# Inputs laid out by features on the host, and the first modulation and projection in quarters of the features

**Trace summary.** The page is one execution under the profiler, slowest core; times in us unless marked ns, Lnnn a source line. Parts: engine busy times, 40 slices in busy tenths (PEclk is TensorE's granted clock), DMA queues, the critical chain, the costliest instruction groups (busy, mean ns, idle before and its releaser), DMA issues.

```text
span 1150.3 us, 14163 instructions
## 1 busy us (share of the span) xinstructions
PE 1105.8 (96%) x5770; PEld 493.7 (43%) x5770; DVE 413.9 (36%) x849; ACT 191.2 (17%) x387; POOL 21.6 (2%) x54
## 2 busy tenths in 40 slices
PE   7999999999999999999999998999999999999996
PEld 5777778743333333333333333333333333333332
DVE  3156553353333333333333334333333333333325
ACT  2162224321111111111111111111111111111112
POOL 1101100000000000000000000000000000000001
PEclk9999999999999999999999998999999999999998
DMA  9987977989999999999999999999999999999994
GB/s 350 410 325 288 375 233 279 410 316 407 430 411 428 427 426 435 429 431 432 429 431 433 432 430 435 424 426 436 427 432 434 426 433 433 428 436 430 430 425 178
DMA packets 33535, 461.03 MB, mean 401 GB/s; under 512 B 5876, under 2 KB 6848, under 8 KB 12584
## 3 DMA queue, kind: packets, MB, share of 16 engines
q1 hardware_dynamic: 27280, 449.65, 93.0%
q0 software_dynamic: 2688, 9.47, 2.3%
q10 hardware_dynamic: 3512, 1.14, 0.5%
HBM read 455.60 MB, written 4.65 MB: 400 GB/s over the span
## 4 chain that ended last, share of the span: by engine, by line
PE 78%; DMA 19%; DVE 1%; ACT 1%; issue 0%; ACTq 0%; SPq 0%; DVEq 0%
PE bank L1455 30%; DMA ring<-in_w_up 18%; PE bank L1511 15%; PE bank L1109 9%; PE bank L1496 5%; PE bank L1428 4%; PE bank L1340 3%; PE bank L1473 3%; PE bank L1054 1%; PE bank L1437 1%; DMA ring<-in_gn_gla 1%; PE bank L1484 1%; PE bank L1035 1%; PE bank L1190 1%; PE bank L1303 1%; PE bank L1221 0%
## 5 line engine op out<-in xcount | busy, mean ns | idle before, releaser
L1455 PE MATMUL bank<-ring,arena 128*64 128x512 f32 x2016 | 445.8, 594 | 21.8 <-DMA ring<-in_w_up 21.8
L1455 PEld LDWEIGHTS bank<-ring,arena 128*64 128x64 f32 x2016 | 140.7, 137 | 317.4 <-issue 282.9
L1511 PE MATMUL bank<-ring,arena 128*64 128x512 f32 x992 | 219.7, 595 | 0.0
L1511 PEld LDWEIGHTS bank<-ring,arena 128*64 128x64 f32 x992 | 68.6, 137 | 129.5 <-issue 129.4
L1109 PE MATMUL bank<-arena,ring 128*128 128x264 f32 x448 | 105.6, 390 | 0.8 <-DVE arena L1730 0.8
L2091 DVE COPY arena<-bank 128x512 f32<-128x512 f32 x32 | 22.1, 692 | 196.0 <-PE bank L1455 196.0
L908 ACT ACTIVATE arena<-bank 128x512 f32<-128x512 f32 x32 | 19.1, 598 | 440.2 <-PE bank L1455 440.2
L1109 PEld LDWEIGHTS bank<-arena,ring 128*128 128x128 f32 x448 | 83.1, 190 | 18.1 <-issue 4.5
L2145 DVE TENSOR_TENSOR arena<-bank,arena 128x512 f32<-128x512 f32 x32 | 22.1, 691 | 189.4 <-PE bank L1511 189.4
L2140 DVE TENSOR_TENSOR arena<-arena,bank 128x512 f32<-128x512 f32 x128 | 79.1, 679 | 3.8 <-PE bank L1496 3.8
L1496 PE MATMUL bank<-arena,gpickT 64*128 64x512 f32 x248 | 78.7, 628 | 0.0
(11 more groups left out here) (340 smaller groups left out, 681.4 us busy)
## 6 DMA issues: line engine op xcount, KB each, us to landing
ring<-in_w_up SPq DMA_DIRECT2D x46, 4096.0 KB, 30.5
ring<-in_w_down SPq DMA_DIRECT2D x22, 4096.0 KB, 28.1
ring<-in_w_up SPq DMA_DIRECT2D x33, 2048.0 KB, 14.7
ring<-in_w_down SPq DMA_DIRECT2D x17, 2048.0 KB, 15.3
ring<-in_w_ada SPq DMA_DIRECT2D x24, 1024.0 KB, 9.6
ring<-in_w_in SPq DMA_DIRECT2D x14, 1024.0 KB, 12.0
ring<-in_w_o SPq DMA_DIRECT2D x4, 1024.0 KB, 8.2
arena<-in_w_up SPq DMA_DIRECT2D x5, 512.0 KB, 18.7
```

What stands on the lines that cost most here:

```text
L1455: last = mm(bank[64 * half:64 * half + 64, b, :], xe[:, par, k % 4, k // 4, :], src[:, 512 * half:512 * half + 512], start=(k == 0), stop= ...
L1511: last = mm(bank[64 * half:64 * half + 64, b, :], acts[:, k, :], src[:, 512 * half:512 * half + 512], start=(k == 0), stop=(k == KT - 1))
```

**Timings so far.**

- time, median of 3 runs: 1152.74 us (1152.52 to 1154.73)
- time of the profiled execution: 1152.03 us
- its span: 1150.3 us
- PE busy: 1105.8 us (96%)
- DVE / ACT busy: 413.9 us (36%) / 191.2 us (17%)
- DMA: 461.03 MB, mean 401 GB/s
- mean granted clock of TensorE: 0.993
- chain that ended last, by engine: PE 78%, DMA 19%, DVE 1%, ACT 1%

**Computes.**

```python
mod = (silu(c) @ w_ada + b_ada)[:, None, :]
sh1, sc1, g1, sh2, sc2, g2 = jnp.split(mod, 6, axis=-1)
h = rms_norm(x, norm1_g) * (1.0 + sc1) + sh1
o, s_hg_new, s_gl_new = token_mixers(h, ...)     # begins with proj = h @ w_in
x = x + g1 * o
h = rms_norm(x, norm2_g) * (1.0 + sc2) + sh2
x = x + g2 * moe_ffn(h, ...)                     # 32 experts, 12 MB of weights each
```

**Change tried.** On the host, x, the conditions, the small vectors and the up biases are laid out with features on the partitions, so that each comes by plain transfers and the transposes on TensorE are gone. The sum of squares of x, which ScalarE took along the rows, is now eight matmuls of the squared tiles with a matrix of ones. The first modulation and HF go in quarters: two blocks of w_ada, copy, transpose, modulation of two feature tiles, while HF works on the two tiles before. Each of HF's two blocks of w_in is loaded in two halves, the second one behind two or four more blocks of w_ada. The up biases are loaded after the first modulation and are waited for only ahead of the experts.

```diff
-FRONT = ([("ada", 0, k) for k in range(5)] + [("in", 1, 0)]
-         + [("ada", 0, k) for k in range(5, 8)] + [("in", 1, 1)]
+FRONT = ([("ada", 0, 0), ("ada", 0, 1), ("in", 1, 0)] + [("ada", 0, k) for k in range(2, 6)] + [("in", 1, 1)]
+         + [("ada", 0, 6), ("ada", 0, 7)]
          + [("in", c, s) for c in (0, 2) for s in range(2)]
...
-MIDDLE = ([("bup",)] + [("proj", HF, i) for i in range(4)]
+MIDDLE = ([("proj", HF, i) for i in range(4)]
...
-            sp.dma_start(xraw[:, 0, :], a["x_prompt"][0, 0:P, :]).then_inc(sem("x_in"), 16)
-            sp.dma_start(xraw[:, 1, :], a["x_prompt"][0, P:TP, :]).then_inc(sem("x_rest"), 16)
-            sp.dma_start(xraw[0:TS, 2, :], a["x_sample"][:, 0, :]).then_inc(sem("x_rest"), 16)
+            for half, name in enumerate(("x_in", "x_rest")):
+                own = slice(4 * T * half, 4 * T * half + 4 * T)
+                sp.dma_start(r_x[:, own], a["x"][:, own]).then_inc(sem(name), 16)
...
-                sp.dma_start(ring[:, slot, :], src).then_inc(sem(f"slot{slot}"), 16)
+                if (kind, c) == ("in", HF):
+                    sp.dma_start(ring[:, slot, 0:1024], src[:, 0:1024]).then_inc(sem("half_in"), 16)
+                else:
+                    sp.dma_start(ring[:, slot, :], src).then_inc(sem(f"slot{slot}"), 16)
+                if (kind, c) == ("ada", 0) and s % 4 == 3:
+                    rest = FRONT_SLOT[FRONT_AT[("in", HF, s // 4)]]
+                    sp.dma_start(ring[:, rest, 1024:2048], a["w_in"][HF, s // 4][:, 1024:2048]).then_inc(sem(f"slot{rest}"), 16)
...
# ScalarE
-            act.dma_start(craw[0:8, :], a["c_prompt"].rearrange("b (k p) -> (b k) p", p=P)).then_inc(sem("c_in"), 16)
-            act.dma_start(craw[8:72, :], a["c_sample"].rearrange("b (k p) -> (b k) p", p=P)).then_inc(sem("c_in"), 16)
-            for rows, src in ((slice(0, 8), a["norm1_g"][0].rearrange("(k p) -> k p", p=P)),
...
-                act.dma_start(vec[rows, :], src).then_inc(sem("vec_in"), 16)
-            act.dma_start(bup, a["b_up"][0]).then_inc(sem("bup_in"), 16)
+            act.dma_start(scr[:, 0:72], a["c"]).then_inc(sem("c_in"), 16)
+            act.dma_start(vecT[:, :], a["vec"]).then_inc(sem("vec_in"), 16)
...
+            for k in (0, 2):
+                od.did(A(tmpT[:, k:k + 2, :], xT[:, k:k + 2, :], ACT.Square), sem("xsq_act"))
...
-            for h in range(2):
-                act.wait_ge(sem("ada_psum"), h + 1)
-                own = slice(256 * h, 256 * h + 256)
-                od.did(A(adasb[:, own], bank[:, HALF_BANK[h], own], ACT.Copy), sem("ada_sb"))
+            for q in range(QUARTERS):
+                act.wait_ge(sem("ada_psum"), q + 1)
+                own = slice(P * q, P * q + P)
+                od.did(A(adasb[:, own], bank[:, QUARTER_BANK[q % 2], own], ACT.Copy), sem("ada_sb"))
...
+            act.dma_start(bupT[:, :, :].rearrange("p k e -> p (k e)"), a["b_up"]).then_inc(sem("bup_in"), 16)
# TensorE
+            for n, (k, name) in enumerate(((0, "act"), (4, "dve"), (2, "act"), (6, "dve"))):
+                pe.wait_ge(sem(f"xsq_{name}"), n // 2 + 1)
+                for kk in (k, k + 1):
+                    last = mm(bank[:, 0, 0:T], ones[:, :], tmpT[:, kk, :], start=(kk == 0), stop=(kk == KT - 1))
+            last.then_inc(sem("stat_psum"), 1)
...
-            for j in range(3):
-                ada_half(0, j)
-            pe.wait_ge(sem("bup_in"), 16)
-            for k in range(16):
-                c0 = 512 * (k // 4) + k % 4
-                last = tr(bank[:, BUP_BANK, 32 * k:32 * k + 32], bup[:, c0:c0 + 4 * P - 3:4], ident[0:NE, 0:NE])
-            last.then_inc(sem("aux_psum"), 1)
-            aux[0] += 1
-            ada_half(0, 3)
-            ada_half(1, 0, (0,))
-            half_back(0)
-            ada_half(1, 0, (1,))
+            for j in range(2):
+                ada_quarter(0, j)
+            quarter_back(0)
             for _ in range(EARLY_FILL):
                 mm(bank[:, proj_bank(0), 0:P], ones[:, :], ident[:, :], start=True, stop=True)
...
-            proj_part(HF, 0, range(4))
-            ada_half(1, 1)
-            proj_part(HF, 1, range(4))
-            ada_half(1, 2)
-            pe.wait_ge(sem("aux_used"), AUX_END[("bup",)])
-            proj_part(HF, 2, range(4))
-            ada_half(1, 3)
-            proj_part(HF, 3, range(2))
-            half_back(1)
-            proj_part(HF, 3, range(2, 4))
+            for q in range(QUARTERS - 1):
+                ada_quarter(q + 1, 0)
+                for i in range(4):
+                    proj_part(HF, i, range(2 * q, 2 * q + 2))
+                    if i == 1:
+                        ada_quarter(q + 1, 1)
+                    if i == 2:
+                        quarter_back(q + 1)
...
# VectorE
-            modulate(1)
+            for q in range(1, QUARTERS):
+                modulate(q)
+                if q + 1 < QUARTERS:
+                    normed(q + 1)
```

More of the change, by code:

```diff
@@ L104, in aux_units @@
         return 2 if task[2] == 0 or task[1] == 1 else 1
-    return {"bup": 1, "vs": 1, "vt": 2, "kdt": 3, "state": 3, "sam": 1, "samt": 1, "out": 4}.get(task[0], 0)
+    return {"vs": 1, "vt": 2, "kdt": 3, "state": 3, "sam": 1, "samt": 1, "out": 4}.get(task[0], 0)
 FADE_AT = {("proj", HI, 0): 0, ("proj", HI, 1): 1, ("proj", HI, 2): 2, ("proj", HI, 3): 3, ("proj", GV, 0): 4, ("proj", GV, 1): 5}
 RENEW_AT = {("lev", 0, 4): 0, ("lev", 0, 5): 1, ("lev", 0, 7): 2, ("lev", 1, 1): 3, ("lev", 1, 4): 4, ("lev", 1, 5): 5}
-AUX_BANK = [6, 7, 0]
-HALF_BANK = [1, 6]
+AUX_BANK = [7, 0, 6]
+QUARTER_BANK = [1, 6]
 def proj_bank(n):
@@ L125 @@
     AUX_END[_task] = AUX_AT[_task] + aux_units(_task)
-BUP_BANK = 5
+QUARTERS = 4
 EARLY_FILL = 10
@@ L133, in front_uses @@
 def front_uses():
-    for k in range(8):
+    for k in range(6):
+        yield "ada", 0, k
+    yield "in", HF, 0
+    for k in range(6, 8):
         yield "ada", 0, k
@@ L140, in front_uses @@
         elif task[0] == "proj" and task[2] == 3:
-            yield "in", task[1], 0
+            if task[1] != HF:
+                yield "in", task[1], 0
             yield "in", task[1], 1
@@ L149, in is_plain @@
     kind, c, i = what
-    return not ((kind == "ada" and (i == 7 or (c == 0 and i == 3))) or (kind == "in" and i == 1) or kind == "out")
+    return not ((kind == "ada" and (i == 7 or (c == 0 and i % 2 == 1))) or (kind == "in" and i == 1) or kind == "out")
 FRONT_USED = {}
@@ L402, in build_step @@
         qz = r_tmp[:, 0:1536].rearrange("p (u b c) -> p u b c", u=NQ, b=TS)
[L404 to L407, removed]
+        craw = scr[:, 0:72].rearrange("p (k c) -> p k c", k=KT)
+        cexp = scr[:, 128:200].rearrange("p (k c) -> p k c", k=KT)
+        xrstd = r_gv[:, 0:T]
         siluT = scr[:, 15896:16152].rearrange("p (k c) -> p k c", k=KT)
-        bup = scr[0:NE, 2840:4888]
         adasb = scr[:, 1536:2048]
@@ L438, in front_released @@
             kind, c, s = FRONT[n]
-            if kind == "ada" and c == 0 and s == 3:
-                return "ada_psum", 1
+            if kind == "ada" and c == 0 and s % 2 == 1:
+                return "ada_psum", s // 2 + 1
             if kind == "ada" and s == KT - 1:
-                return "ada_psum", c + 2
+                return "ada_psum", c + QUARTERS
             if kind == "in" and s == 1:
@@ L707, in sigmoid @@
                 od.did(A(x, x, ACT.Exp, scale=-1.0), signal)
[L710 to L717, removed]
@@ L719, in _ @@
-            act.wait_ge(sem("c_in"), 32)
+            act.wait_ge(sem("c_in"), 16)
             od.did(A(cexp, craw, ACT.Exp, scale=-1.0))
             sigmoid(cexp, sem("csig_ready"))
-            for k in range(1, KT, 2):
-                act.wait_ge(sem("xT_psum"), k + 1)
-                od.did(A(xT[:, k, :], bank[:, k, 0:T], ACT.Copy), sem("xT_act"))
+            act.wait_ge(sem("x_in"), 16)
+            for k in (0, 2):
+                od.did(A(tmpT[:, k:k + 2, :], xT[:, k:k + 2, :], ACT.Square), sem("xsq_act"))
@@ L727, in ada_copy @@
+            act.wait_ge(sem("const_ready"), 1)
+            act.wait_ge(sem("stat_psum"), 1)
+            od.link(A(xrstd, bank[:, 0, 0:T], ACT.Ln, scale=1.0 / D, bias=eps_col[:, 0:1]))
+            od.did(A(xrstd, xrstd, ACT.Exp, scale=-0.5), sem("rstd_ready"))
             def ada_copy(r):
-                act.wait_ge(sem("ada_psum"), r + 2)
-                act.wait_ge(sem("adaT_psum"), r + 1)
+                act.wait_ge(sem("ada_psum"), r + QUARTERS)
+                act.wait_ge(sem("adaT_psum"), r + QUARTERS - 1)
@@ L1005, in _ @@
             pe.wait_ge(sem("ident_ready"), 1)
[L1007 to L1015, removed]
@@ L1017, in _ @@
-            pe.wait_ge(sem("xT_act"), 4)
-            pe.wait_ge(sem("xT_dve"), 4)
+            for n, (k, name) in enumerate(((0, "act"), (4, "dve"), (2, "act"), (6, "dve"))):
[3 more added lines that the diff above has]
+            last.then_inc(sem("stat_psum"), 1)
             pe.wait_ge(sem("silu_ready"), 1)
```

(109 more changed lines are left out.)

**Outcome.** Run time stayed within half a per cent, up by 0.26%.

The changed kernel takes 1155.82 us (1155.12 to 1156.98) against 1152.73 us of the kernel before: ratio 1.0026, 95% interval 1.0019 to 1.0034. It is slower by 3.1 us; 6.5 us faster was forecast.

The account below looks back on a forecast made before the run. The prediction took the arrival of w_ada to bound the first 45 us in place of TensorE; HF ending 6.6 us sooner, carried to the end as 6.5, gave 1152.7 less 6.5, 1146.2 us, range 1143.8 to 1149.5.

Parts of the forecast that it names:

- The step that the first projection ends 6.6 us sooner: First projection (HF): last w_ada block arrives at 31.2 us, HF ends near 38.8 instead of 45.4 us, 6.6 us sooner.
- The step that the whole amount lasts to the end, since the transfers have room: Expert stream: transfers 5% busy from 175 to 180 us, so it starts and ends sooner by the whole amount, 1146.2 us.
- The rival of a lower clock between arriving blocks: First modulation: TensorE, idle between arriving blocks, gets lower clock for some 10 us of work; about 1156 us; slower: 0.03.

**Why the prediction was wrong.**

**The measured outcome, and its cause.** The change brought the second projection 5.2 us and the first block of the second modulation 5.1 us forward, and yet made the kernel 3.1 us slower, because a wait of GpSimd stayed as it was while what it waits for became another piece of work. GpSimd waits until a counter of TensorE's auxiliary pieces of work (`aux_psum`) has reached 1. Before, the first piece was the transposes of the up biases, done by 21.6 us; after, it is the first half of the first decay level of the recurrence, done by 68.4 us, and the loads of the sample states, which stand behind this wait, were asked for at 69.4 instead of 39.4 us. With this one wait taken away the changed kernel took 1147.13 us, 5.8 us less than the kernel before in the same measurement (1152.94 us), and with the same wait put one piece later the kernel before took 1163.13 us, 10.2 us more.

**The path of the loss.** The states come late, after a transfer of 11.07 us. ScalarE's copies of the third projection stand in its program behind the fading of the states, and the first fading waited 10.73 us for its state; TensorE then waited 1.3 and 5.0 us for these copies. The idle time then lowers its granted clock to 0.50, 1.2 GHz, and four transposes and sixteen records take 0.5 and 1.8 us longer (1.02 for 0.53, 5.35 for 3.56). Together that is 8.6 us: 5.1 us ahead at the first block of the second modulation becomes 3.5 us behind. The Trainium skill, in "TensorE: Matmul & The Clock Gate", section "Part 1: The HAM clock gate (the "warmup" mystery)", says that the throttled clock is the default and that activity releases it. The trace agrees: the clock fell in idle time (0.56 from 82 to 84 us) and was 1.00 again from 90 us, behind work at the lower clock from 84.57 us on. With filler matmuls in that idle time the clock stayed at 1.00, the wait remained, and the kernel took 1153.77 instead of 1155.82 us.

**The step that the first projection ends 6.6 us sooner: right in kind, too large by 1.0 us, and 1.4 us for what follows it.** The first projection (HF) ended at 39.83 instead of 45.4 us, 5.6 us sooner, and the second (HQ) began at 40.21 us, 5.2 us sooner. The prediction took the arrival of w_ada as the bound, at 31.2 us, perhaps 30.5, and put TensorE's own work under it, from 11.4 to 37.2 us. The arrival was reckoned well: the last block, asked for at 14.20 us, landed 17.3 us later, at 31.5 us. But TensorE took it up only at 32.26 us; none of its matmuls up to there waited for a block, so its own work was the bound. That work was put too small: it began at 12.26 us, behind 5.86 us of matmuls for the sum of squares; the 64 records of HF took about 15.7 instead of 14.4 us; and two waits, 0.4 us for the copy of the first quarter and 0.7 us for the last modulation, were not in the sum. The remaining 0.4 us between HF and HQ is a wait for ScalarE, which issued six transfers ahead of its copies of HF. With GpSimd's wait taken away, spreading these issues out brought HQ from 40.80 to 40.0 us and the kernel from 1147.13 to 1146.31 us, a difference that the traces show and the totals alone do not.

**The step that the whole amount lasts to the end, since the transfers have room: this is the one that failed.** Its evidence, transfers at 5% between 175 and 180 us, was right for the expert stream: once GpSimd's wait is gone, the 4.5 us by which the output projection ahead of the experts comes sooner (189.90 against 194.43 us) become 5.0 us of span, and the 1147.13 us lie inside the forecast range. But the step took for granted that all work between the first projection and the experts is released by what moved. It put nothing at the loads of the sample states, which hung on a count to which a removed producer had contributed. In the changed kernel the 5.1 us were gone long before the experts: TensorE waited 6.3 us for copies behind these states and lost 2.3 us more to the lower clock, so that the output projection came 3.5 us later than before (197.94 against 194.43 us). The removal was in the diff, in the list of TensorE's work; the waiter was not.

**The rival of a lower clock between arriving blocks, 1156 us.** The number came close by accident. The clock was 1.00 in every window up to 80 us; it fell only 40 us behind the first projection, as a consequence of another wait, and made up 2.3 of the 8.6 us.

**What to carry to other kernels.**

When a change removes or moves a producer that adds to a counted semaphore, list every waiter on that semaphore on every engine, above all those that the diff doesn't touch: a wait for the count 1 is still met, only by something else and at another time. A gain in an early stage reaches the end only if the loads for the next stages are also asked for by what became earlier, so compare when each queue issues, not only when TensorE works. A transfer that an engine waits for or issues delays every copy that stands behind it in that engine's program.

**What the runs showed of the hardware.**

- In the changed kernel TensorE stood idle for 1.3 us, worked for 1.1 us and stood idle for 5.0 us. Its granted clock was 0.63 from 82 to 83 us and 0.50 from 83 us on, stayed there when work began again at 84.57 us, and was 0.96 from 89 to 90 us and 1.00 behind that. It cost 2.3 us on top of the wait. Twenty filler matmuls of 128 columns in the idle time held the clock at 1.00.
- Six transfers issued by ScalarE in one go (64 KB, 256 KB and four of 16 KB) while the DMA engines were full (share 1.02) kept its queue for 5.8 us, two of the 16 KB ones for 1.98 and 1.70 us. Spread out between its copies, at the same share, the 16 KB ones took 0.3 to 0.4 us each.
- 3.1 MB of states asked for at 36.5 us, in a stretch of full transfers (share 1.03, 406 GB/s), made TensorE wait for no block of weights. Whether they caused the 0.6 us by which ScalarE's issues ended later there (40.07 against 39.48 us) is not shown.
